# Expert rows fetched by an indirect transfer, and the router taken from the turned residual, in a two-layer trunk with eight experts

### What does this kernel compute?

```python
# 256 tokens, D=1024, layer 0: S5 mixer + dense SwiGLU; layer 1: differential attention + experts
def rms_norm(x, g):
    return x * lax.rsqrt(jnp.mean(x * x, -1, keepdims=True) + 1e-6) * g

def swiglu(h, w_gate_up, w_down):
    g, u = jnp.split(h @ w_gate_up, 2, axis=-1)
    return (jax.nn.silu(g) * u) @ w_down

def moe_ffn(h, router, w_gate_up, w_down):          # 8 experts, D_FF=2816, top 2
    logits = h @ router
    top_vals, top_idx = lax.top_k(logits, 2)
    gates = softmax(top_vals)
    combine = sum over k of one_hot(top_idx, 8) * gates
    y = 0
    for e in range(8):
        y = y + combine[:, e:e+1] * swiglu(h, w_gate_up[e], w_down[e])
    return y

for i in range(2):
    x = x + mixer_i(rms_norm(x, norm_mix_g[i]))
    x = x + ffn_i(rms_norm(x, norm_ffn_g[i]))       # ffn_1 is moe_ffn
return rms_norm(x, final_norm_g)
```

### What does the change do?

The router no longer waits for the norm. The residual itself is turned (float32, unsplit), the router's weights are multiplied by the norm's weights beforehand, and each token's logits are multiplied by its reciprocal root on VectorE. The normed tokens are written to DRAM (`xn_rows`) by GpSimd's DMA. For each expert, TensorE multiplies `pick` by a column with the token numbers (the column 2E+1 of `gates`), VectorE turns the result into an integer index for each slot, GpSimd starts an indirect DMA that fetches 128 rows of 4 KB into `xe`, and `gather` is eight transposes of `xe`. The gather in the loop moves from behind part 11 of block `two` to behind its first two down parts. GpSimd's subtraction that made `xn_lo` goes, and ScalarE's rounding to `xn_hi` too. The gates are worked out after the first index, and four of the six first `lo` parts of the experts are split after that.

```diff
@@ GpSimd
-                pool.wait_ge(xn_hi_ready, c + 1)
-                pool.tensor_tensor(xn_lo[:, c, :], xn[:, c, :], xn_hi[:, c, :].bitcast(F32), ALU.subtract
-                                   ).then_inc(xn_split, 1)
+                pool.wait_ge(xn_ready, 2 * TC + c + 1)
+                pool.dma_start(xn_rows[c * P:(c + 1) * P, :], xn[:, c, :]).then_inc(xn_out, 16)
+            pool.wait_ge(xn_out, 16 * TC)
+            def rows_of_slots(n, g):
+                pool.wait_ge(token_ready, g + (E * n + 1))
+                pool.indirect_dma_start(xe[:, :], None, xn_rows[:, :],
+                                        bass.IndirectOffsetOnAxis(ap=slot_token[:, 0:1], axis=0)).then_inc(xe_in, 16)
@@ ScalarE
+            for k in range(2):
+                act_e.wait_ge(xT_ps, k + 1)
+                activation(xT[:, 4 * k:4 * k + 4, 0:P], bank(4 + k).rearrange("p (dc t) -> p dc t", dc=4), ACT.Copy
+                           ).then_inc(x0T_sb, 1)
             square(1, wo_add, TC * WO_BLOCKS)
-            round_hT()
-            act_e.wait_ge(logitsT_ps, 1)
-            for c in range(TC):
-                activation(xn_hi[:, c, :], xn[:, c, :], ACT.Copy).then_inc(xn_hi_ready, 1)
@@ VectorE
             normalise(0)
-            for p in range(4, 6):
-                split_lo(dve, Before, 2 * FIRST_WO + p + PART_SLOTS)
             dve.wait_ge(part_used, 2 * FIRST_MOE)
             add_wo(1)
+            for k in range(2):
+                dve.wait_ge(xT_ps, 3 + k)
+                dve.tensor_copy(xT[:, 4 * k:4 * k + 4, P:2 * P], bank(6 + k).rearrange("p (dc t) -> p dc t", dc=4)
+                                ).then_inc(x1T_sb, 1)
             normalise(1)
-            lo_hT()
-            split_block_end(2 * FIRST_MOE)
...
+                dve.wait_ge(logit_ps, c + 1)
+                step(ts(rt[:, c, 0, :], bank(c)[:, 0:E], small[:, 8 + c:9 + c], None, mul))
...
+            def tokens_of_slots(n, g):
+                dve.wait_ge(slot_ps, g + (E * n + 1))
+                dve.tensor_copy(slot_token[:, :], bank(7)[:, 2 * E + 1:2 * E + 2]).then_inc(token_ready, 1)
+                dve.tensor_copy(slot_gates[:, :], bank(7)[:, 0:2 * E + 1]).then_inc(slot_sb, 1)
...
+                    if q == 7 and not last:
+                        tokens_of_slots(n, it + 1)
                     if q == WIDE - 1:
                         hidden_of(two)
-                        if not last:
-                            gathered(it + (E * n + 2))
+                    if q == WIDE + FETCHED - 1 and not last:
+                        gathered(it + (E * n + 2))
@@ TensorE
-            norm_transposes(0, 40, 6)
-            keep_running(14, 2)
...
-            for dc in range(DC):
-                ins = split_mm(bank(7)[0:E, 0:SEQ], both((router_hi, router_lo), every, dc), both(hT, every, dc),
-                               dc == 0, dc == DC - 1)
+            for c in range(TC):
+                for k in range(2):
+                    pe.wait_ge(wo_add, WO_BLOCKS * c + k + 1)
+                    for n in range(4):
+                        dc = 4 * k + n
+                        ins = transpose(bank(4 + 2 * c + k)[:, n * P:(n + 1) * P], x_res[:, c, dc * P:(dc + 1) * P])
+                    ins.then_inc(xT_ps, 1)
...
+                    ins = mm(bank(c)[:, 0:E], xT[:, dc, c * P:(c + 1) * P], router_g[:, dc, :],
+                             start=(dc == 0), stop=(dc == DC - 1))
...
             def gather(n):
-                pe.wait_ge(pick_ready, 4 * n)
+                pe.wait_ge(xe_in, 16 * n)
                 for dc in range(DC):
-                    for c in range(TC):
-                        for k, z in enumerate((xn_hi, xn_lo)):
-                            ins = mm(bank(6, 2)[:, dc * P:(dc + 1) * P], z[:, c, dc * P:(dc + 1) * P], pick_r[:, c, :],
-                                     start=(c == 0 and k == 0), stop=(c == TC - 1 and k == 1))
+                    ins = transpose(bank(6, 2)[:, dc * P:(dc + 1) * P], xe[:, dc * P:(dc + 1) * P])
                 ins.then_inc(gather_ps, 1)
+            def slot_sums(n, b=7):
+                pe.wait_ge(pick_ready, TC * n)
+                for c in range(TC):
+                    ins = mm(bank(b)[:, 0:2 * E + 2], pick[:, c, :], gates[:, c, :], start=(c == 0), stop=(c == TC - 1))
+                ins.then_inc(slot_ps, 1)
@@ TensorE, other_blocks
-                wide(two, 4, 11)
+                wide(two, 4, 6)
+                if not last:
+                    slot_sums(it + (E * n + 2))
+                wide(two, 6, WIDE)
+                down(two, 0, FETCHED)
                 if not last:
                     pe.wait_ge(pickT_sb, it + ((E + 1) * n + 2))
+                    pe.wait_ge(slot_sb, it + (E * n + 2))
                     gather(it + (E * n + 2))
-                wide(two, 11, WIDE)
-                down(two)
+                down(two, FETCHED)
```

More of the change, by code:

```diff
@@ L94 @@
 SCATTERS = 2 * (E + 1)
+FETCHED = 2
 assert STAGE % PART_SLOTS == 0 and STAGE == 2 * RAW_SLOTS and 2 * FIRST_MOE % PART_SLOTS == 0
@@ L154, in trunk @@
         small = sb("small", [P, 64])
+        token_no = small[:, 60:60 + TC]
         beside = ExitStack()
@@ L158, in trunk @@
         beside.close()
+        xe = sbuf_in(beside)("xe", [P, D])
         final_gain = sbuf_in(beside)("final_gain", [P, D])
         beside.close()
-        xn_hi = sbuf_in(beside)("xn_hi", [P, TC, D], F32R)
-        xn_lo = sbuf_in(beside)("xn_lo", [P, TC, D], F32R)
-        beside.close()
+        xT_stack = ExitStack()
+        xT = sbuf_in(xT_stack)("xT", [P, DC, SEQ])
+        xT_stack.close()
         hT_hi = sb("hT_hi", [P, DC, SEQ], F32R)
@@ L289, in trunk @@
         router = sm("router", [P, DC, E])
-        router_hi = sm("router_hi", [P, DC, E], F32R)
-        router_lo = sm("router_lo", [P, DC, E], F32R)
-        logitsT = sm("logitsT", [E, SEQ])
+        gain_col = sm("gain_col", [P, DC])
+        router_g = sm("router_g", [P, DC, E])
         rt = sm("rt", [P, TC, 12, E])
@@ L295, in trunk @@
         key = sm("key", [P, TC, 2 * E + 1])
-        gates = sm("gates", [P, TC, 2 * E + 1])
+        gates = sm("gates", [P, TC, 2 * E + 2])
         passes = sm("passes", [P, 8])
@@ L300, in trunk @@
         slot_gate = sm("slot_gate", [P, 1])
+        slot_token = sm("slot_token", [P, 1], U32)
         moe_stack.close()
@@ L311, in trunk @@
         rel_scratch = nc.dram_tensor("rel_scratch", [P, H * RELW], F32, kind="Internal")
+        xn_rows = nc.dram_tensor("xn_rows", [SEQ, D], F32, kind="Internal")
         x32_in, xres_in = sem("x32_in"), sem("xres_in")
@@ L351, in trunk @@
         oT_ps, wo_add = sem("oT_ps"), sem("wo_add")
-        (router_in, router_hi_ready, router_split, logitsT_ps, logitsT_sb, logit_ps, top_diff, top_exp,
+        (router_in, router_scaled, xT_ps, x0T_sb, x1T_sb, logit_ps, top_diff, top_exp,
          sel_ready, cnt_ps, routed) = (
-            sem("router_in"), sem("router_hi_ready"), sem("router_split"), sem("logitsT_ps"), sem("logitsT_sb"),
+            sem("router_in"), sem("router_scaled"), sem("xT_ps"), sem("x0T_sb"), sem("x1T_sb"),
             sem("logit_ps"), sem("top_diff"), sem("top_exp"), sem("sel_ready"),
             sem("cnt_ps"), sem("routed"))
-        xn_hi_ready, xn_split = sem("xn_hi_ready"), sem("xn_split")
+        xn_out, xe_in, token_ready = sem("xn_out"), sem("xe_in"), sem("token_ready")
+        first_token_ps, gates_ready = sem("first_token_ps"), sem("gates_ready")
         pick_ready, gather_ps, xeT_hi_ready, xeT_lo_ready = (
             sem("pick_ready"), sem("gather_ps"), sem("xeT_hi_ready"), sem("xeT_lo_ready"))
-        pickT_ps, pickT_sb, slot_gate_sb = sem("pickT_ps"), sem("pickT_sb"), sem("slot_gate_sb")
+        pickT_ps, pickT_sb, slot_ps, slot_sb, slot_gate_sb = (
+            sem("pickT_ps"), sem("pickT_sb"), sem("slot_ps"), sem("slot_sb"), sem("slot_gate_sb"))
         gate_silu, hidden_ready, turned_ps, turned_hi_ready, turned_lo_ready = (
@@ L655, in load_first_of_pass @@
                                      ).then_inc(router_in, 16)
+                        sp.dma_start(gain_col[:, :], norm_ffn_g[1, :].rearrange("(dc p) -> p dc", p=P),
+                                     allow_slow_non_contiguous=True).then_inc(router_in, 16)
                 for t in range(RAW_SLOTS):
@@ L699, in _ @@
             pool.iota(slot_no[:, :], [[1, P]], base=0, channel_multiplier=0,
-                      allow_small_or_imprecise_dtypes=True).then_inc(pool_const, 3)
+                      allow_small_or_imprecise_dtypes=True).then_inc(pool_const, 2)
+            pool.iota(token_no, [[P, TC]], base=0, channel_multiplier=1,
+                      allow_small_or_imprecise_dtypes=True).then_inc(pool_const, 1)
             pool.wait_ge(pool_const, CONSTS)
@@ L750, in _, with rows_of_pass @@
             for c in range(TC):
-                pool.wait_ge(xn_hi_ready, c + 1)
-                pool.tensor_tensor(xn_lo[:, c, :], xn[:, c, :], xn_hi[:, c, :].bitcast(F32), ALU.subtract
```

(133 more changed lines are left out.)

4 lines of the change are left out of this document (removed).

### Where does the old version spend its time?

How to read it: one execution, slowest core, us unless ns; L and a number is a source line. 1 busy time by engine, 2 the same in 40 slices (tenths; PEclk the granted TensorE clock), 3 DMA queues, 4 the chain that set the end, 5 groups by cost and what they waited for, 6 DMA issues and landing times.

```text
span 1310.6 us, 20428 instructions
## 1 busy us (share of the span) xinstructions
PE 1257.3 (96%) x7025; PEld 1082.8 (83%) x7025; DVE 1024.8 (78%) x1272; ACT 872.0 (67%) x1077; POOL 71.5 (5%) x75
## 2 busy tenths in 40 slices
PE   3899999999999899999999999999999999999995
PEld 2788888888898788898898898898898898898894
DVE  7965555555567775988988988988988989989994
ACT  8625544444556635777877877877877877877883
POOL 4725000000000010000000000000000000000000
PEclk8899999999999998999999999999999999999997
DMA  7069955553370224999999999999999999999950
GB/s 130 34 158 353 344 184 185 191 193 129 128 258 33 82 97 173 395 382 352 321 376 354 318 379 352 321 381 348 325 382 343 328 381 335 331 380 336 335 195 34
DMA packets 132523, 349.00 MB, mean 266 GB/s; under 512 B 22384, under 2 KB 63536, under 8 KB 121008
## 3 DMA queue, kind: packets, MB, share of 16 engines
q1 hardware_dynamic: 132464, 348.24, 74.8%
HBM read 343.22 MB, written 2.62 MB: 264 GB/s over the span
## 4 chain that ended last, share of the span: by engine, by line
PE 88%; DVE 6%; ACT 4%; issue 1%; SPq 0%; DMA 0%; DVEq 0%; ACTq 0%
PE ps L1949 26%; PE ps L1951 26%; PE ps L1950 26%; PE ps L1766 4%; PE ps L2222 2%; DVE lo L474 1%; PE ps L1859 1%; PE ps L2263 1%; PE ps L2264 1%; DVE xn L1385 1%; PE ps L1895 1%; PE ps L1824 1%; ACT hi L468 1%; ACT xn L768 1%; PE ps L1838 0%
## 5 line engine op out<-in xcount | busy, mean ns | idle before, releaser
L474 DVE TENSOR_TENSOR lo<-raw,hi 128x1024 fp32r<-128x1024 f32 (+1 forms) x668 | 754.1, 1170 | 188.9 <-ACT hi L468 172.8
L468 ACT ACTIVATE hi<-raw 128x1024 fp32r<-128x1024 f32 (+1 forms) x674 | 674.2, 1019 | 291.2 <-PE ps L1951 290.3
L1949 PE MATMUL ps<-hi,xeT_hi 128*128 128x512 f32 (+1 forms) x768 | 288.0, 375 | 0.0
L1951 PE MATMUL ps<-hi,xeT_lo 128*128 128x512 f32 (+1 forms) x768 | 285.1, 371 | 0.0
L1950 PE MATMUL ps<-lo,xeT_hi 128*128 128x512 f32 (+1 forms) x768 | 284.9, 371 | 0.0
L1951 PEld LDWEIGHTS ps<-hi,xeT_lo 128*128 128x128 f32 x768 | 144.1, 188 | 20.3
L1949 PEld LDWEIGHTS ps<-hi,xeT_hi 128*128 128x128 f32 x768 | 144.5, 188 | 19.5
L1950 PEld LDWEIGHTS ps<-lo,xeT_hi 128*128 128x128 f32 x768 | 144.3, 188 | 19.6
L1949 PE MATMUL ps<-hi,turned_hi 128*128 128x512 f32 x352 | 137.6, 391 | 2.7 <-issue 2.7
L1951 PE MATMUL ps<-hi,turned_lo 128*128 128x512 f32 x352 | 137.9, 392 | 0.0
L1950 PE MATMUL ps<-lo,turned_hi 128*128 128x512 f32 x352 | 137.8, 391 | 0.0
(11 more groups left out here) (318 smaller groups left out, 1355.9 us busy)
## 6 DMA issues: line engine op xcount, KB each, us to landing
raw<-in_moe_w_gate_up_dram SPq DMA_DIRECT2D x256, 512.0 KB, 6.1
raw<-in_moe_w_down_dram SPq DMA_DIRECT2D x88, 1024.0 KB, 6.7
raw<-in_moe_w_gate_up_dram SPq DMA_DIRECT2D x128, 384.0 KB, 4.1
raw<-in_ffn_w_gate_up_dram SPq DMA_DIRECT2D x44, 512.0 KB, 6.0
raw<-in_attn_w_qkv_dram SPq DMA_DIRECT2D x24, 512.0 KB, 4.6
raw<-in_ffn_w_down_dram SPq DMA_DIRECT2D x22, 512.0 KB, 4.4
raw<-in_ssm_w_glu_dram SPq DMA_DIRECT2D x16, 512.0 KB, 6.6
raw<-in_attn_w_o_dram SPq DMA_DIRECT2D x8, 512.0 KB, 10.0
```

Of the source, the lines that this page charges most:

```text
L468: nc.scalar.activation(hi[at.slot(p)][:, 0:at.width(p)], raw[r][:, cols], ACT.Copy).then_inc(hi_ready, 1)
L474: dve.tensor_tensor(lo[at.slot(p)][:, 0:at.width(p)], raw[r][:, cols], hi[at.slot(p)][:, 0:at.width(p)].bitcast(F32), ALU.subtract).then_i ...
L1949: mm(o, left[0], right[0], start=first, stop=False)
L1951: return mm(o, left[1], right[0], start=False, stop=last)
```

### What were the times without the change?

| | before |
|---|---|
| median of 3 | 1311.15 us |
| the profiled execution | 1312.35 us, span 1310.6 us |
| PE busy | 1257.3 us (96%) |
| DVE busy | 1024.8 us (78%) |
| ACT busy | 872.0 us (67%) |
| POOL busy | 71.5 us (5%) |
| DMA, mean | 266 GB/s, 349.00 MB moved |
| chain that ended last | PE 88%, DVE 6%, ACT 4%, issue 1% |

### Faster or slower?

The kernel now needs 1.8% less time.

The kernel after takes 1288.11 us (median of four, 1284.44 to 1289.31); the kernel before, run beside it, takes 1311.09 us. The ratio is 0.9818, with a 95% interval of 0.9801 to 0.9835, so it is 1.8% faster. The profiled execution of the kernel after took 1284.44 us, with a span of 1282.7 us: it is the fastest of the four, while the profiled execution before (1312.35 us) is slower than the four beside it (1310.06 to 1312.06 us). So the difference between the two profiles, 27.9 us, is larger than the 23.0 us between the medians.

What follows compares the result with a forecast made beforehand. The prediction took TensorE to bound the loop over the experts. From 1311.15 us it took 18.0 for the loop's gathers and 9 net ahead of the loop, and added 1 for small waits: 1285 us, range 1277 to 1297.

Steps and rivals of the forecast that it cites:

- The loop: In the expert loop: eight transposes replace each of seven gathers, 2.57 us less each, 18.0 us together.
- The 1 us allowed for small waits: An allowance of 1 us for small waits, added to the forecast time, with no place in the kernel named.
- DMA as the weak point: In the loop: about 4% more moved per microsecond, just short of full share; rows must land within some 9 us.
- the way to a slower kernel: In the loop: TensorE waits over 4 us per fetch, first fetch eats the routing's gain; about 1321 us; slower: 0.04.
- Ahead of the loop: From second half's residual add to first gather: 13 us of gains against 4 us of added transfers and index, net 9.
- the logits no longer wait for the norm, its turning and its splitting: In the routing: these three leave the way to the logits, estimated at 5 us earlier.
- 4 us of stretched operations: In the routing: without GpSimd's 4.69 us subtraction, about 4 us of stretched small operations and late gates leave the index's way.
- The first gather's shrinking: Ahead of the loop: the first gather shrinks from 5.19 to about 1 us.
- the store, the index and the fetch (4 us): Ahead of the loop: writing normed rows, index product and indirect transfer with its start put 4 us on the way.

### Why was the prediction right, and where its steps were not?

The forecast was 1285 us with a range of 1277 to 1297; 1288.11 was measured. The main cause of the gain is that TensorE bounds the loop over the experts and seven gathers in it became shorter: eight transposes of fetched rows (0.87 us on the chain) in place of 32 products (3.52 us). A turn of the loop went from 98.93 to 96.63 us, together 16.1 us of the 23.0 between the medians. With 32 products on the rounded rows put back into the loop and the rest kept, a turn took 99.3 us and the kernel 1303.39 us, against 1286.27 with the transposes.

**The loop: right in mechanism, 1.9 us too large.** The forecast took each gather in the loop as 2.57 us shorter, 18.0 us in all; 16.1 came. The change also moved the small products of `pick` with the gates and token numbers to a place in the loop where VectorE's `pick` is not ready yet: seven waits, 2.6 us in all. With these products one part of the weights later the waits were gone, a turn took 96.28 us (2.65 less than before, all that the gather lost), and the kernel 1283.58. The 1 us allowed for small waits in the forecast covers part of this and was too little by about as much again.

**DMA as the weak point: right.** The forecast expected about 4% more bytes per microsecond in the loop, just short of the full share, and rows that land within 9 us. The turn moved 365 GB/s, 3.7% more, at a share of 0.97, after 352 at 0.96. The fetches landed in 7.3 to 7.8 us and had 9.75. TensorE did not wait for them once in the loop, so the way to a slower kernel never opened.

The Trainium skill, "DMA: Bandwidth & Descriptors", section "Anatomy of one DMA — SWDGE (gpsimd) path", fits such a transfer as 2.0 us plus its bytes over 436 GB/s, an estimate of 3.2 us for these 512 KB. The trace shows 4.3 us where the queues were nearly idle and 7.4 in the loop.

**Ahead of the loop: the size about right, two of its steps wrong.** 9 us were forecast. The profiles show 10.65 us in an execution of 1284.44 us and 7.36 us in one of 1288.39 (37.45 us before; 26.80 and 30.09 after, from the first residual add to the first expert).

- That the logits no longer wait for the norm, its turning and its splitting was put at 5 us. The two experts of every token were known at 475.81 or 476.56 us where it had been 483.49, so this step gave about 7 us. It is the largest part of what was gained ahead of the loop. No run has the new router alone in the old kernel, so its worth is read from these times.
- GpSimd's subtraction does hold VectorE: two operations on 16 columns took 2.38 and 2.28 us beside it, and 0.17 each with the subtraction left out of the kernel before. That kernel took 1306.34 instead of 1311.62 us. But the step as put, that 4 us of stretched operations leave the way to the index, is not how it acted in the old kernel: the gather started only 1.6 us earlier, as 48 unread products filled TensorE anyway. The rest lay on TensorE's clock. Before, a pause of 1.2 us ahead of the first gather was followed by some 7 us at the lower level, 1.2 GHz; without the subtraction there was no pause, the clock stayed at 2.4 GHz and the gather took 3.77 us instead of 5.19. That the pause is the cause is not shown: the new kernel has one of 1.20 us ahead of its first expert, and the clock stays up behind it.
- The first gather's shrinking (4 us) was set against the store, the index and the fetch (4 us). That nothing was left of the two came true by luck, as neither was on the way, and the 5.19 us that the gather was priced from held 1.4 us of the lower clock. From the index to the first expert's product it took 9.68 us with the fetch and 9.68 us without it, because VectorE's own queue (gates, three fills with zeros, four `lo` parts of the weights, the rest of the rows) ends last.

The Trainium skill, "GPSIMD Engine Reference", section "Specifications", says that GpSimd's SBUF interfaces are shared with VectorE and contend with VectorE's instructions that have two SBUF inputs or run in a two-port mode. The trace agrees for the 2.38 us operation: it has two inputs in SBUF, and it is back at 0.17 us when GpSimd does nothing. The 2.28 us copy has one input, and whether it ran in a two-port mode no run here shows.

**Not foreseen: the routing now runs partly at the lower clock.** In the new kernel TensorE's granted clock stands at its lower level for 3 to 10 us from about the end of the router's products. Between the two profiled executions this moved the index of the first expert by 3.30 us (479.89 and 483.19), and the two took 1284.44 and 1288.39 us. The forecast named nothing of this. Of the 3.1 us by which the median lies above 1285, the loop accounts for 0.9 (1.9 missing, less the 1 us allowed); the other 2.2 are of the size of this spread and are not split further.

### What carries over to other kernels?

Where one engine is busy for a whole turn of a loop, count that engine's time first, and then look for new waits: a gather by index in place of a gather by products took 2.65 us off TensorE and paid 2.30, the rest being a wait for another engine. Half a megabyte more per turn cost nothing here, with the rows landing before their place in TensorE's order and the DMA at a share of 0.97. A small product that needs another engine's fresh result can be worth placing one step later: it gave back 0.35 us per turn. In a short serial stretch such as a router, look for the engine whose queue ends last before pricing a transfer, and read the granted clock there as well as the chain.

### What did the runs show of the hardware?

- Two subtractions of 128x1024 on GpSimd (4.69 us together) stretched VectorE operations of 0.17 us to 2.38 and 2.28 us, as long as one of the subtractions each (2.37 us).
- The granted clock fell to its lower level in two situations: behind a pause of TensorE (1.2 us in the kernel before, 1.73 us in the kernel with unread products between the router's), and, in the new kernel, during or right behind 32 passes of 8 columns with no pause at all, TensorE busy for 4.00 of 4 us on either side. With wide products between the narrow ones the fall came only behind the later pause. A pause does not always do it: behind the 1.20 us ahead of the new kernel's first expert the clock stayed at 1.00. What brings it down stays open; a kernel with neither narrow passes nor a pause in the routing was not run.
- A core moved 365 GB/s over a whole turn of 96.60 us, and 411 GB/s in a stretch of 8.9 us (652.90 to 661.80), in the second half of which a fetch of rows by index was under way.
